# Alternating PSUM banks, a reordered VectorE list and weight low parts on VectorE in one layer of an encoder

### Which function is being tuned?

```python
for i in range(DEPTH):                                   # 2 layers
    a = rmsnorm(h, attn_norm_g[i]); z = a @ w_in[i]      # 1024 -> 2304
    ...                                                  # attention (8 heads) and a gated 3-tap convolution
    h = h + mixed @ w_out[i]
    f = dwconv3(rmsnorm(h, ffn_norm_g[i]) @ w_up[i], ffn_conv_w[i])   # 1024 -> 2 x 2816, 3 taps along tokens
    g, up = jnp.split(f, 2, axis=-1)
    h = h + (jax.nn.silu(g) * up) @ w_down[i]            # 2816 -> 1024
    h = h + jax.nn.sigmoid(h @ w_ple_gate[i]) * (p[i] @ w_ple_proj[i])
```

### What does the change do?

The banks: in the up-projection, jobs with odd i use the second bank of their slot, and `ready` waits for the slot's job that last used the same bank (`bank_user_before`), two jobs back for i = 1 to 10. This holds for both layers.

The lists: `up_side` is split into `up_empty`, which fixes the middle pads ahead of the emptying and straight from PSUM (with `r_mid`, two columns made once), and `up_taps`. VectorE's order for pair i becomes: empty A, product low part of pair i-1, a weight low part, taps of A, empty B, a weight low part, taps of B. ScalarE's centre tap waits for `emptied` in both layers, and each of its weight high parts stands one place later, behind a centre tap. The pads of the fix-up now signal the taps through `up_filled`.

The low parts: GpSimd makes those of tiles 1 to 27 as before, and VectorE those of tiles 28 to 93: two in each pair, one after each half's pairs, one after each of the first seven down jobs, and one ahead of each gate job while there are any.

```diff
+OTHER_BANK = FIRST_JOBS + tuple((s, AT_UP[f] + i) for f in range(HALVES) for i in range(1, HALF, 2) for s in "AB")
+POOL_LOWS = 2 * AT_UP[0] + 2
...
+        r_mid = sb("r_mid", [P, 2])
...
-            return ps[s][:, 512:1024] if (s, k) in FIRST_JOBS else ps[s][:, 0:512]
+            return ps[s][:, 512:1024] if (s, k) in OTHER_BANK else ps[s][:, 0:512]
+
+        def bank_user_before(s, k):
+
+            up = [AT_UP[f] + i for f in range(HALVES) for i in range(1, HALF)]
+            return k - 2 if k == 1 or k in up else k - 1
...
-                pe.wait_ge(emptied[s].sem, emptied[s].done(l, k - 2 if k == 1 else k - 1))
+                pe.wait_ge(emptied[s].sem, emptied[s].done(l, bank_user_before(s, k)))
... ScalarE
                 def up_centre_tap(i, f, side):
                     n = f * HALF + i
-                    if l == 0:
-                        act.wait_ge(up_filled[side].sem, up_filled[side].done(l, n))
-                    else:
-                        act.wait_ge(emptied["AB"[side]].sem, emptied["AB"[side]].done(l, AT_UP[f] + i))
+                    act.wait_ge(emptied["AB"[side]].sem, emptied["AB"[side]].done(l, AT_UP[f] + i))
...
                 def ffn_pair(f, i):
-                    w_high(l)
...
                     up_centre_tap(i, f, 0)
+                    w_high(l)
                     act.wait_ge(up_right[0].sem, up_right[0].done(l, f * HALF + i))
...
+                    up_centre_tap(i, f, 1)
                     w_high(l)
-                    up_centre_tap(i, f, 1)
... GpSimd
-                if l or g == JOBS:
+                if l or g == POOL_LOWS:
...
                 for f in range(HALVES):
                     for i in range(HALF):
-                        w_low(l)
-                        w_low(l)
                         multiply(f, i)
-                    for m in range(8):
-                        w_low(l)
                 for m in range(KT):
-                    if m + 2 < KT:
-                        w_low(l)
... VectorE
+            ahead = [POOL_LOWS]
+
+            def w_low(l):
+
+                g = ahead[0]
+                if l or g == JOBS:
+                    return
+                ahead[0] += 1
+                (s, k), n, i = slot_of(g), weight_tiles_of(g) * P, g % PARTS
+                if g < POOL_LOWS + 2:
+
+                    dve.wait_ge(lo_made[s].sem, lo_made[s].done(l, k - 1))
+                low((hi_made[s], lo_made[s]), (l, k), w_lo[i][:].rearrange("p k n -> p (k n)")[:, 0:n],
+                    raw[ring_of(l, s, k)][:, 0:n], w_hi[i][:].rearrange("p k n -> p (k n)")[:, 0:n])
...
-                def up_side(f, i, side):
-                    n, s = f * HALF + i, "AB"[side]
+                def up_empty(f, i, side):
+                    n, s, k = f * HALF + i, "AB"[side], AT_UP[f] + i
+                    dve.wait_ge(up_right[side].sem, up_right[side].done(l, n - 1))
+                    if l == 0:
+                        dve.wait_ge(job_done[s].sem, job_done[s].done(l, k))
+                        nc.vector.tensor_tensor(up_in[side][:, MID_PADS], bank_of(l, s, k)[:, T // 2:T // 2 - 2:-1],
+                                                r_mid[:], ALU.mult).then_inc(up_filled[side].sem, 1)
+                    empty(s, l, k, up_in[side], with_pads=True)
+
+                def up_low(f, i):
+                    low((act_hi_made, act_lo_made), (l, f * HALF + i), act_lo[:, i, :], up_out[1], act_hi[:, i, :])
+
+                def up_taps(f, i, side):
+                    n = f * HALF + i
                     buf, out = up_in[side], segs(l, up_out[side][:, 0:n_own])
-                    empty(s, l, AT_UP[f] + i, buf, with_pads=True)
                     if l == 0:
-                        dve.wait_ge(emptied[s].sem, emptied[s].done(l, AT_UP[f] + i))
-                        mid_pads(buf).then_inc(up_filled[side].sem, 1)
+                        dve.wait_ge(up_filled[side].sem, up_filled[side].done(l, n))
...
                 for f in range(HALVES):
                     for i in range(HALF):
-                        up_side(f, i, 0)
-                        up_side(f, i, 1)
-                        if l == 0:
-                            low((act_hi_made, act_lo_made), (l, f * HALF + i), act_lo[:, i, :], up_out[1],
-                                act_hi[:, i, :])
+                        up_empty(f, i, 0)
+                        if l == 0 and i:
+                            up_low(f, i - 1)
+                        w_low(l)
+                        up_taps(f, i, 0)
+                        up_empty(f, i, 1)
+                        w_low(l)
+                        up_taps(f, i, 1)
+                    if l == 0:
+                        up_low(f, HALF - 1)
+                    w_low(l)
                     for m in range(KT):
...
+                        if m < KT - 1:
+                            w_low(l)
...
                 for m in range(KT):
                     s, k = "AB"[m % 2], AT_PLE + m // 2
                     g = gate[m][:, 0:n_own]
+                    w_low(l)
                     dve.wait_ge(emptied[s].sem, emptied[s].done(l, k))
```

More of the change, by code:

```diff
@@ L285, in trunk_program @@
         proj_done, p_gated = event("proj_done", 8), event("p_gated", 8)
-        picked, own_ready, own_made, r_own_made, kv_gained = (
-            ctx.enter_context(nc.semaphore(n)) for n in ("picked", "own_ready", "own_made", "r_own_made", "kv_gained"))
+        picked, own_ready, own_made, r_own_made, kv_gained, r_mid_made = (
+            ctx.enter_context(nc.semaphore(n)) for n in ("picked", "own_ready", "own_made", "r_own_made", "kv_gained",
+                                                         "r_mid_made"))
         const_in, vec_set, tables_in, spread_set, eps_set, y_out = (
@@ L1754, in _ @@
                 dve.wait_ge(r_copied.sem, r_copied.done(l, 3))
+                if l == 0:
+                    nc.vector.tensor_scalar(r_mid[:], r_in[:, T // 2:T // 2 - 2:-1], flags[:, FL_MID:FL_MID + 1], None,
+                                            ALU.mult).then_inc(r_mid_made, 1)
+                    dve.wait_ge(r_mid_made, 1)
                 for f in range(HALVES):
                     for i in range(HALF):
-                        up_side(f, i, 0)
-                        up_side(f, i, 1)
-                        if l == 0:
-                            low((act_hi_made, act_lo_made), (l, f * HALF + i), act_lo[:, i, :], up_out[1],
-                                act_hi[:, i, :])
+                        up_empty(f, i, 0)
[6 more added lines that the diff above has]
+                        up_taps(f, i, 1)
+                    if l == 0:
+                        up_low(f, HALF - 1)
+                    w_low(l)
                     for m in range(KT):
```

### What does the profiler show before the change?

One profiled execution on the slowest core, in us unless ns is written; L12 is line 12 of the kernel. 1 busy time (PEld: TensorE's weight loads), 2 busy tenths in 40 slices (PEclk: granted clock), 3 DMA queues, 4 the chain that ended last, 5 costly groups with the idle time before them and its releaser, 6 DMA issues.

```text
span 986.0 us, 12145 instructions; the slowest of 8 cores (959.8 to 986.0 us)
## 1 busy us (share of the span) xinstructions
PE 912.2 (93%) x4640; PEld 764.0 (77%) x4640; DVE 563.5 (57%) x922; ACT 335.7 (34%) x595; POOL 317.3 (32%) x182
## 2 busy tenths in 40 slices
PE   4997999989898888799998888999999999999998
PEld 3775888778686777678887666787776989999998
DVE  5378889868846667620366666653335774431521
ACT  5344455543333333321233233323222362320210
POOL 2343133243334444453344444543440010000100
PEclk9998888888989999899999999899998886888999
DMA  8242011113312222323222223142118635786961
GB/s 261 65 113 70 22 50 57 44 43 101 92 56 73 86 86 74 116 88 85 68 82 86 76 74 118 59 154 76 43 65 291 202 126 178 239 289 192 310 242 65
DMA packets 31451, 113.84 MB, mean 115 GB/s; under 512 B 4986, under 2 KB 5370, under 8 KB 31138
## 3 DMA queue, kind: packets, MB, share of 16 engines
q1 hardware_dynamic: 31394, 113.07, 36.3%
HBM read 111.30 MB, written 0.44 MB: 113 GB/s over the span
## 4 chain that ended last, share of the span: by engine, by line
PE 56%; DVE 27%; ACT 8%; issue 5%; POOL 3%; DMA 1%; SPq 0%; ACTq 0%; DVEq 0%; POOLq 0%
PE psA L504 10%; PE psB L504 10%; DVE mix L1746 6%; PE psA L494 5%; PE psA L495 5%; PE psA L496 5%; PE psB L494 4%; PE psB L496 4%; PE psB L495 4%; DVE mix L1336 3%; DVE mix L1750 3%; ACT mix L1114 3%; POOL mix L1251 2%; ACT w_hi L850 2%; DVE h L1717 1%
## 5 line engine op out<-in xcount | busy, mean ns | idle before, releaser
L1176 POOL TENSOR_TENSOR w_lo<-raw,w_hi 128x1024 fp32r<-128x1024 f32 (+1 forms) x93 | 238.6, 2567 | 374.4 <-ACT w_hi L850 374.4
L494 PE MATMUL psA<-in_hi,w_hi 128*128 128x512 f32 x280 | 119.4, 426 | 44.0 <-DVE mix L1346 27.4
L850 ACT CAST w_hi<-raw 128x1024 fp32r<-128x1024 f32 (+1 forms) x94 | 103.1, 1098 | 109.9 <-PE psA L496 61.5
L1746 DVE SCALAR_TENSOR_TENSOR mix<-mix,vc 128x512 f32<-128x512 f32 (+1 forms) x88 | 88.1, 1002 | 69.7 <-ACT mix L1114 69.7
L494 PE MATMUL psB<-in_hi,w_hi 128*128 128x512 f32 x280 | 116.5, 416 | 0.0
L495 PE MATMUL psA<-in_lo,w_hi 128*128 128x512 f32 x280 | 113.9, 407 | 0.0
L496 PE MATMUL psA<-in_hi,w_lo 128*128 128x512 f32 x280 | 113.3, 405 | 0.0
L496 PE MATMUL psB<-in_hi,w_lo 128*128 128x512 f32 x280 | 112.3, 401 | 0.0
L495 PE MATMUL psB<-in_lo,w_hi 128*128 128x512 f32 x280 | 112.0, 400 | 0.0
L494 PEld LDWEIGHTS psA<-in_hi,w_hi 128*128 128x128 f32 x280 | 55.1, 197 | 62.9 <-issue 46.2
L1114 ACT ACTIVATE mix<-mix,vc 128x512 f32<-128x512 f32 (+1 forms) x88 | 48.7, 553 | 120.9 <-DVE mix L1346 66.5
(11 more groups left out here) (239 smaller groups left out, 1619.4 us busy)
## 6 DMA issues: line engine op xcount, KB each, us to landing
raw<-in_w_up SPq DMA_DIRECT2D x88, 512.0 KB, 3.6
raw<-in_w_down SPq DMA_DIRECT2D x32, 704.0 KB, 5.3
raw<-in_w_in SPq DMA_DIRECT2D x36, 512.0 KB, 5.2
raw<-in_w_out SPq DMA_DIRECT2D x16, 512.0 KB, 4.2
raw<-in_w_gate SPq DMA_DIRECT2D x16, 512.0 KB, 5.9
h<-in_x SPq DMA_DIRECT2D x4, 512.0 KB, 10.1
mix<-in_w_proj SPq DMA_DIRECT2D x2, 1024.0 KB, 6.5
mix<-mix SPq DMA_DIRECT2D x20, 64.0 KB, 2.0
```

The source lines that it names most:

```text
L494: nc.tensor.matmul(out, hi_w, hi, start=first, stop=False)
L850: nc.scalar.copy(w_hi[g % PARTS][:].rearrange("p k n -> p (k n)")[:, 0:n], raw[ring_of(l, s, k)][:, 0:n]).then_inc(hi_made[s].sem, 1)
L1176: nc.gpsimd.tensor_tensor(w_lo[i][:].rearrange("p k n -> p (k n)")[:, 0:n], raw[ring_of(l, s, k)][:, 0:n], w_hi[i][:].rearrange("p k n -> ...
L1746: nc.vector.scalar_tensor_tensor(out, taps(l, buf, 0), vc[:, l, c:c + 1], out, ALU.mult, ALU.add).then_inc(up_left[side].sem, 1)
```

### What were the times without the change?

| | |
|---|---|
| median of 3 runs | 968.56 us (967.04 to 998.27) |
| span of the profiled execution, slowest core (core 1) | 986.0 us; its own time is not given beside that |
| spans of all cores in it | 959.8 to 986.0 us |
| TensorE matmul busy | 912.2 us (93%) |
| VectorE busy | 563.5 us (57%) |
| ScalarE busy | 335.7 us (34%) |
| GpSimd busy | 317.3 us (32%), of which weight low parts 238.6 us |
| DMA | 113.84 MB, 36.3% of 16 engines |

### Did it help?

The edit saved 5.0% of the run time.

The changed kernel takes 922.4 us, the kernel before 968.4 us beside it: ratio 0.950, 95% interval 0.947 to 0.954. The forecast was 921, range 912 to 942. One of the four runs of each kernel took about 998 us (997.7 and 998.3; in the changed kernel's, four cores had a mean granted clock of 0.84 to 0.87), and the ratio is that of the other three.

A forecast was written before the change was run, and what follows sets the result against it. The prediction took a 13.3 us ring over three engines to bound the up-projection pairs, against TensorE's 10.88. Savings of 21.2, 20.4 and 5.8 us, together 47.4, off 968.56 gave 921 us, range 912 to 942.

The forecast's parts named there:

- TensorE sets the pace at 10.88 us a pair: Layer 1 up-projections: with the ring broken, a tile pair takes TensorE's own 10.88 us, not 13.3; chance 0.76.
- the two big terms: Layer 1's two up stages: savings of 21.2 us in the first and 20.4 us in the second.
- The down stages, 5.8 us: Layer 1's two down stages: without the 3.21 us rests, no half clock after them, saving 2.9 us each, 5.8 together.
- The sum: Up stages 21.2 and 20.4 us plus down stages 5.8: together 47.4 us off the median of 968.56.
- Two banks in turn: Up-projection: A needs only the bank emptied a whole pair earlier, which takes the emptying out of TensorE's way.
- Weight low parts on VectorE: 66 low parts leave GpSimd, at 1.224 us for 1024 columns and 1.62 for 1408, so nothing of 2.4 us holds VectorE up.
- The start: Pair 0 of the up-projection: A(1)'s weight is ready with 0.6 us to spare, so no cost, at worst 1 to 2 us once.
- Room: Up-projection: VectorE's list sums to 7.96 us a pair, under 10.88, with A's weight 2.4 us early.
- Rival B: Up-projection: VectorE low parts take 2.4 us each, a pair takes about 12 us, total about 937; chance 0.13.
- the ring: Up-projection: a closed chain over VectorE, GpSimd and ScalarE, 13.3 us from one emptying of bank A to the next.
- Rival C: From 282 to 740 us: denser TensorE work brings the granted clock to 0.81, giving 1017 us, slower; chance 0.05.
- Rival D: The gain doesn't reach the end, given back at layer 2's first weights or by partial clock loss: 955 to 975; chance 0.06.

The follow-up runs named there:

- e1_banks: The kernel before with the two banks in turn and nothing else of the change: 969.4 us, ratio 1.000.
- e4_one_bank: The changed kernel with one bank for each slot again, new order and moved low parts kept: 921.7 us, ratio 0.950.
- e3_lows: The kernel before with weight low parts from tile 28 on made by VectorE, old order, one bank: 926.9 us, ratio 0.955.
- e2_order: The changed kernel with one bank and all weight low parts back on GpSimd, leaving the new lists and PSUM fix-up: 919.7 us, ratio 0.949.
- e8_twice: The changed kernel with VectorE making each weight low part of the up-projections twice, 44 more instructions: 926.9 us, ratio 0.956.

### Why was the prediction right, and where it wasn't?

**TensorE sets the pace at 10.88 us a pair**: right, on all eight cores. Of the two big terms, 21.2 us was forecast for the first up stage and 130.0 - 108.8 = 21.2 was measured; 20.4 for the second and 140.1 - 119.7 = 20.4 measured.

**The down stages, 5.8 us**: this is the term that the prediction had wrong. On core 1, from which it was forecast, a stage took 64.8 us and now takes 60.4, so the term is 8.8. Core 5 is like it. On the other six cores the two stages gained 5.5 to 6.1 us together, close to the forecast, but from other sources. Core 3 of the kernel before, first products of down, up, down and gate jobs:

```profile
406.83 0.47 PE L494 MATMUL psA<-act_hi,w_hi 128*128 128x512 f32 x1 [1.59 <-issue]
...
469.94 0.39 PE L494 MATMUL psA<-in_hi,w_hi 128*128 128x512 f32 x1
...
610.05 0.47 PE L494 MATMUL psA<-act_hi,w_hi 128*128 128x512 f32 x1 [3.21 <-issue]
...
673.72 0.40 PE L494 MATMUL psA<-in_hi,w_hi 128*128 128x512 f32 x1
```

There the two stages gained 63.1 - 60.4 = 2.7 and 63.7 - 60.4 = 3.3 us. Its first rest was 1.59 us, and the clock stayed at 1.00. Even behind a rest of 3.21 us it doesn't always fall to a half: behind its second one core 3 was granted 0.62 for 4 us (first row), and core 0 the full clock (second and third row), on a stage of 63.1 us.

```profile
610.00:614.00 4.00, 3.95 (x11) 3.17 (x12) 3.21 (x2) 0.72 (x1) 3.17 (x1) 0.62 0.00 0
```

```profile
614.45 0.47 PE L494 MATMUL psA<-act_hi,w_hi 128*128 128x512 f32 x1 [3.21 <-issue]
```

```profile
614.00:618.00 4.00, 3.55 (x15) 2.92 (x16) 3.58 (x2) 0.64 (x2) 3.23 (x1) 1.00 0.00 0
```

Three things make up the term. The start address gives 3.5 us on every core; one row could have told me to ask for it, products of the up stage at 389 ns and of the down stage at 396. The half clock costs core 1 2.7 us a stage (14 products in 6.0 us, 3.3 at 0.2333 each), against the 2.9 forecast, but it is a matter of cores 1 and 5 in this execution, not of all. And where the clock stayed up, TensorE stopped 0.7 us, 15 us into the stage, for the low part of pair 10's product, which at half clock comes in time. In core 0's list of waits (261 to 700 us: total, times, longest):

```profile
PE psA L494 <- DVE act_lo L1296: 1.4, 2, 0.7
```

The changed kernel has no such wait. So the half clock was worth only 64.8 - 63.1 = 1.7 us a stage. A clock loss taken as common to all cores stood in the sum where six cores had an address effect and this wait; that the sizes agree is luck.

**The sum**: from A(1) to the first gate job the changed kernel takes 349.2 us on every core, the kernel before 399.6 on cores 1 and 5 and 396.2 to 396.9 on the others. The four terms are thus 50.4 us on two cores and 47.0 to 47.7 on six. I forecast 47.4, and the medians differ by 46.0. Behind the first gate job the changed kernel takes 0.4 us more than cores 2 to 7 did before. Ahead of A(1) it takes 1.2 us more on the mean of the eight cores (281.7 against 280.5), but single cores lie anywhere from 277 to 286 us, so that this part is not clear of the spread.

**Two banks in turn**: wrong as a cause. They bring nothing (`e1_banks`, `e4_one_bank`). By the prediction's own schedule the new order empties bank A at 1.0, and TensorE wants it at 5.44; I had the numbers that made the second bank idle, and credited it with the gain all the same.

**Weight low parts on VectorE**: the cost was right (1.22 us for 1024 columns, as in the earlier trace rows, and 1.62 for 1408), and moving them is enough by itself (`e3_lows`), but it isn't needed beside the new lists (`e2_order`). The start cost nothing, as forecast: A(1) follows B(0) without an idle time. The fix-up from PSUM took 0.16, inside the bounds and under the 0.23 taken.

**Room**: VectorE's list was put at 7.96 us a pair and is 7.29. With 2.5 us more, and its wait of 1.4 us for the product's high part, it goes 0.29 us past TensorE's pace (`e8_twice`).

**Rival B** (VectorE takes the ring's place) didn't happen, and its price was too high: with that much VectorE work, though without a GpSimd low part beside it, the pair goes to 11.17 us, not 12 (`e8_twice`). **Rival C** (the clock): 400 us of gapless products on eight cores at a granted 1.00. The 0.81 of the earlier trace rows wasn't common to a die either: from 100 to 255 us cores 0, 1, 4 and 5 of the kernel before were granted 0.81, and the other four 0.94 to 0.99. Both are against the rule quoted in the prediction (the Trainium skill, "TensorE: Matmul & The Clock Gate", the clock-gate part), as far as these executions go. **Rival D**: the gain arrives at the end but for the 0.4 us behind the first gate job.

### What carries over to other kernels?

A list of waits names where a ring of engines touches the bottleneck, and a buffer added at that place only moves the wait; add up the ring, and cut it where the sum gets under the bottleneck's own period. When several cuts are made together, take them apart: here either of two was enough and the third did nothing. In these traces a GpSimd low part cost VectorE time only where it had started first and VectorE's instruction read SBUF (the side tap, and the small fix-up too); an emptying from PSUM was never held up. So new lists were worth as much as moving the work.

### What did the hardware show that was not expected?

- fp32r products of 128x128 by 512 follow each other at 0.2267 us (389 ns each) where the moving operand starts at byte 157056 of a partition, and at 0.2333 us (396 ns) where it starts at 157024 or 157088; a tensor of 8 floats in front switches it both ways. The fast one is a multiple of 64 and also of 128, the slow ones are 32 past a multiple of 64; no other places were tried, so which multiple counts is open.
- TensorE held a granted clock of 1.00 for 400 us without a gap on all eight cores at once, in the profiled execution.
- A rest of TensorE of 3.21 us was followed by a granted clock of 0.50 on one core, 0.62 on another and 1.00 on a third, in one execution of the same program.
- VectorE instructions that don't depend on each other overlap by about 0.09 us in the trace.
